# Split passes for a second layer's keys and values, a reordered first layer, a moved wait of the weights' queue, and last rows by TensorE

### What does this kernel compute?

```python
# T = 256 tokens, D = 1024, 2 layers, all in float32
mem_n = rmsnorm(mem, mem_norm_g)
for i in range(2):
    proj = rmsnorm(h, norm_mix_g[i]) @ w_in[i]          # conv input | SSM input | gates g_a, g_b
    # branch A: GLU, causal depthwise conv (512 channels, 31 taps), layernorm, silu, @ w_conv_pw
    # branch B: 32 groups of 16 channels drive a 64-dim complex diagonal scan, gelu, GLU by w_ssm_glu
    h = h + (g_a * y_a + g_b * y_b) @ w_out[i]
    q = (rmsnorm(h, norm_xattn_g[i]) @ w_q[i])
    k, v = split(mem_n @ w_kv[i])                        # 256 x 1024 each
    h = h + (softmax(q k^T / 16) v) @ w_o[i]             # 4 heads
    hn = rmsnorm(h, norm_ffn_g[i])
    h = h + (swiglu(hn) if i == 0 else top_2_of_8_experts(hn))   # experts: 1024 -> 2 x 3584 -> 1024
out = rmsnorm(h, final_norm_g)
```

### Which lines change?

Four things are changed.

- Second layer: both value blocks and the first two of four key chunks are made of three split passes, with high and low parts of the memory (`mem_hi`, `mem_lo`) and of these weights. The order of the mixer is changed.
- First layer: one of four convolution channel groups is computed by TensorE as 31 products with diagonal matrices, which ScalarE builds. The rotations (`turns`) come earlier, and the order of products, state sums and low parts is changed.
- Experts: the wait of the weights' queue for the scattered rows moves from ahead of the fourth chunk to the first use of the rows. Four halves, not six, are split ahead over the loop's edge.
- Last rows: the last expert's rows are no longer stored. The other rows are gathered during the last expert, weighted and added by GpSimd; the last expert's output is weighted and placed by a product with a 128x128 matrix for each token tile.

```diff
-CONV_DVE = CT_
+CONV_DVE = (CT_ - 1, CT_)
+CONV_PE = CT_ - 1
+CV_PARTS = (0, 16, TAPS)
 ...
-                add([("v", l, n, t) for t in range(TT)], [(("a", "w_kv", l, D + BLK * n, c), False, None) for c in range(2)])
+                add([("v", l, n, t) for t in range(TT)],
+                    [(("a", "w_kv", l, D + BLK * n, c), item in MEM_SPLIT[l], "dve") for c in range(2)])
 ...
-                add([("k", l, n, i)], [(("c", "w_kv", l, BLK * n + 256 * i), False, None)])
+                add([("k", l, n, i)], [(("c", "w_kv", l, BLK * n + 256 * i), item in MEM_SPLIT[l], "dve")])
 ...
 MIX = ([("us",), ("memT",), ("ct",), ("v", 0), ("gx", 0), ("kt", 0), ("v", 1), ("gx", 1), ("kt", 1), ("k", 0, 0), ("k", 0, 1),
-        ("gx", 2), ("kt", 2), ("k", 1, 0), ("k", 1, 1), ("gx", 3), ("kt", 3), ("gt", 0), ("inj",), ("gt", 1), ("gt", 2), ("y",),
-        ("gt", 3), ("yT",), ("zg", 0), ("za", 0), ("mean",), ("zg", 1), ("var",), ("za", 1), ("rs",), ("ln",),
+        ("gx", 2), ("kt", 2), ("k", 1, 0), ("k", 1, 1), ("gx", 3), ("kt", 3), ("inj", 0), ("gt", 0), ("inj", 1), ("gt", 1),
+        ("cv", 0), ("gt", 2), ("y",), ("cv", 1), ("yT",), ("gt", 3), ("zg", 0), ("za", 0), ("mean",), ("zg", 1), ("var",),
+        ("rs",), ("za", 1), ("ln",),
         ("ya", 0), ("ya", 1)],
-       [("us",), ("v", 0), ("inj",), ("v", 1), ("k", 0, 0), ("k", 0, 1), ("gt", 0), ("y",), ("k", 1, 0), ("k", 1, 1), ("yT",),
-        ("gt", 1), ("mean",), ("gt", 2), ("var",), ("gt", 3), ("rs",), ("zg", 0), ("ln",), ("za", 0), ("zg", 1), ("za", 1),
+       [("us",), ("v", 0), ("v", 1), ("k", 0, 0), ("k", 0, 1), ("inj", 0), ("inj", 1), ("gt", 0), ("gt", 1), ("y",),
+        ("k", 1, 0), ("k", 1, 1),
+        ("gt", 2), ("yT",), ("gt", 3), ("mean",), ("zg", 0), ("var",), ("za", 0), ("rs",), ("zg", 1), ("ln",), ("za", 1),
         ("ya", 0), ("ya", 1)])
+MEM_SPLIT = ((), (("v", 0), ("v", 1), ("k", 0, 0), ("k", 0, 1)))
 ...
-            def first_experts(self, u0=0, u1=HSLOTS):
+            def first_experts(self, u0=0, u1=AHEAD_H):
 ...
             def expert_rows(it):
 
+                sp.wait_ge(slots_filled, 16 * 2 * TT)
                 sp.wait_ge(ga_done, it * 2 + 2)
                 sp.dma_start(xgt, rows[it + 2]).then_inc(xgt_loaded, 16)
                 sp.wait_ge(ye_ready, it * 4 + 1)
                 sp.dma_start(rows[it], ye).then_inc(ye_stored, 16)
-
-            def last_rows(it):
-
-                sp.wait_ge(ye_ready, it * 4 + 1)
-                sp.wait_ge(ye_stored, it * 16)
-                sp.dma_start(rows[it], ye).then_inc(ye_last, 16)
 ...
             sp.wait_ge(mm_done, AT[("oT", L - 1, H - 1)] + 1)
             for c in range(SPLITS):
                 expert_chunk(0, 0, c)
-            sp.wait_ge(slots_filled, 16 * 2 * TT)
             all_experts(0)
             sp.wait_ge(over_ready, 1)
             most = sp.value_load(over[0:1, 0:1], min_val=0, max_val=T)
             with sp.If(most > P):
                 all_experts(NE)
-                last_rows(2 * NE)
+                sp.wait_ge(e_loaded[SPLITS - 1], 2 * NE * (32 * EC // RAW_E) + 32)
             with sp.Else():
-                last_rows(NE)
+                sp.wait_ge(e_loaded[SPLITS - 1], NE * (32 * EC // RAW_E) + 32)
 ...
-                        token_major([("v", l, item[1], t) for t in range(TT)], memT, None, KD)
+                        if item in MEM_SPLIT[l]:
+                            pe.wait_ge(mem_lo_ready, 1)
+                            token_major([("v", l, item[1], t) for t in range(TT)], mem_hi, mem_lo, KD)
+                        else:
+                            token_major([("v", l, item[1], t) for t in range(TT)], memT, None, KD)
                     elif kind == "k":
-                        channel_major([("k", l, item[1], item[2])], memT, None)
+                        split_ = item in MEM_SPLIT[l]
+                        channel_major([("k", l, item[1], item[2])], mem_hi if split_ else memT, mem_lo if split_ else None)
 ...
+                    elif kind == "cv":
+                        if item[1] == 0:
+                            pe.wait_ge(upad_ready, 1)
+                        pe.wait_ge(diag_ready, CV_PARTS[item[1] + 1])
+                        for k in range(CV_PARTS[item[1]], CV_PARTS[item[1] + 1]):
+                            ins = pe.matmul(ps[:, 7, 0:T], diag[k], upad[:, CONV_PE, k:k + T], start=(k == 0),
+                                            stop=(k == TAPS - 1))
+                        ins.then_inc(cv_done, 1)
 ...
+            last = [bank(len(PLAN) + len(RAT) + k) for k in range(2 * TT)]
+            pe.wait_ge(gated_ready, 1)
+            for t in range(TT):
+                ins = pe.transpose(last[3][:, t * P:(t + 1) * P], pickg[:, t, :], ident[:, :])
+            ins.then_inc(gT_done, 1)
+            pe.wait_ge(gT_ready, 1)
+            pe.wait_ge(ye_final, 1)
+            for t in range(TT):
+                for n in range(2):
+                    pe.matmul(last[2 * t + n], gT[:, t, :], ye[:, n * BLK:(n + 1) * BLK], start=True,
+                              stop=True).then_inc(last_done, 1)
 ...
+            def diagonals(part):
+                for k in range(CV_PARTS[part], CV_PARTS[part + 1]):
+                    w = taps[:, 0, k * CT_ + CONV_PE:k * CT_ + CONV_PE + 1]
+                    nc.scalar.activation(diag[k], ident[:, :], ACT.Copy, scale=w).then_inc(diag_ready, 1)
 ...
+                if l == 1:
+                    nc.scalar.activation(flat(mem_hi), flat(memT), ACT.Copy).then_inc(mem_hi_ready, 1)
 ...
+                        if (l, n) == (0, 0):
+                            act.wait_ge(gq_stored, 64)
+                            act.wait_ge(tq_stored, 64)
+                            diagonals(0)
+                    elif kind == "cv" and item[1] == 0:
+                        act.wait_ge(cv_done, 1)
+                        diagonals(1)
 ...
-                        split.upto(("rs", l))
+                        split.upto(("rs", l) if l == 0 else ("za", l, 1, 1))
 ...
+                if l == 0:
+                    V.sem_inc(upad_ready, 1)
+                else:
+                    note(mem_hi_ready, 1)
+                    V.tensor_tensor(flat(mem_lo), flat(memT), flat(mem_hi).bitcast(F32), ALU.subtract).then_inc(mem_lo_ready, 1)
+                    link(V.memset(hs[:, :, :, 0:1], 0.0))
 ...
+                    if l == 0:
+                        dve.wait_ge(cv_done, 2)
+                        link(V.tensor_scalar(conv[:, CONV_PE, :], ps[:, 7, 0:T],
+                                             cols[:, 0, ROW_CB + CONV_PE:ROW_CB + CONV_PE + 1], None, ALU.add))
 ...
                 if l == 0:
-                    dve.wait_ge(powers_ready, 1)
+                    dve.wait_ge(powers_ready, 2)
+                    turns(V, steps.by, settle, 0, (2, 4, 8))
                     for q in range(4):
                         if q > 0:
                             t_close(0, q - 1)
                         x_powers(0, q)
                         c_powers(0, q)
-                        if q < 3:
+                        if q == 0:
+                            turns(V, steps.by, settle, 0, (16,))
+                        elif q == 1:
+                            turns(V, steps.by, settle, 0, (32,))
+                        elif q == 2:
+                            link(V.memset(hs[:, :, :, 0:1], 0.0))
                             conv_taps(10)
                     low(0, 0)
                     low(0, 1)
                     t_close(0, 3)
-                    dve.wait_ge(powers_ready, 2)
                     decays()
+                    states(0, (1, 0))
+                    low(1, 1)
                     dve.wait_ge(gq_stored, 64)
                     dve.wait_ge(cq_stored, 64)
                     dve.wait_ge(tq_stored, 64)
-                    turns(V, steps.by, settle, 0, (2, 4, 8, 16, 32))
-                    low(1, 0)
-                    states(0, (1, 1))
-                    low(2, 0)
-                    states(1, (2, 1))
-                    low(3, 0)
-                    conv_taps(20)
-                    low(3, 1)
+                    states(1, (2, 0))
+                    low(2, 1)
+                    conv_taps(36)
                     to_tokens(0)
                     to_tokens(1)
-                    conv_taps(20)
-                    split.to(splits_before(TRUNK.bound[("zg", l, 0, 1)]))
+                    low(3, 0)
+                    low(3, 1)
                     for i in range(2):
                         y_low(i)
+                    split.to(splits_before(TRUNK.bound[("zg", l, 0, 1)]))
+                    conv_taps(20)
+                    split.to(splits_before(TRUNK.bound[("zg", l, 1, 1)]))
                     conv_done()
+                    center()
+                    split.to(splits_before(TRUNK.bound[("za", l, 1, 1)]))
                     glu(0)
-                    center()
                     variance()
                     scaled()
-                    swished()
```

(124 more changed lines are left out.)

28 lines of the change are left out of this document (16 added, 12 removed).

### Where does the old version spend its time?

One profiled execution on the slowest core, in us unless ns is written; L12 is line 12 of the kernel. 1 busy time (PEld: TensorE's weight loads), 2 busy tenths in 40 slices (PEclk: granted clock), 3 DMA queues, 4 the chain that ended last, 5 costly groups with the idle time before them and its releaser, 6 DMA issues.

```text
span 1925.1 us, 25837 instructions
## 1 busy us (share of the span) xinstructions
PE 1774.7 (92%) x8443; PEld 1474.7 (77%) x8443; DVE 1517.3 (79%) x1850; ACT 1126.2 (58%) x1266; POOL 83.0 (4%) x165
## 2 busy tenths in 40 slices
PE   6997668989998999889699999999999999999994
PEld 6586557878887788677588888888888888888883
DVE  5778775576867686654489998999989899999996
ACT  5232324353444124443387888878788787887884
POOL 4010001010101000010200000000000000000001
PEclk9998888999998999999799999999999999999997
DMA  7363434367764446442399999999999999999994
GB/s 233 117 234 132 153 109 142 109 208 241 279 202 154 151 169 227 153 154 88 143 410 404 394 392 376 390 375 373 394 364 399 372 378 399 358 393 381 380 393 152
DMA packets 193949, 523.37 MB, mean 272 GB/s; under 512 B 9400, under 2 KB 56904, under 8 KB 192600
## 3 DMA queue, kind: packets, MB, share of 16 engines
q1 hardware_dynamic: 185600, 495.48, 69.4%
q0 software_dynamic: 7280, 25.73, 3.8%
q10 hardware_dynamic: 1000, 1.27, 0.3%
HBM read 495.19 MB, written 27.26 MB: 271 GB/s over the span
## 4 chain that ended last, share of the span: by engine, by line
PE 81%; DVE 10%; issue 3%; DMA 3%; ACT 3%; POOL 1%; ACTq 0%; DVEq 0%; POOLq 0%; SPq 0%
PE ps L819 22%; PE ps L821 22%; PE ps L820 22%; PE ps L855 3%; PE ps L875 3%; DVE w_lo L685 2%; DVE arena L565 2%; PE ps L1177 1%; PE ps L822 1%; PE ps L823 1%; PE ps L824 1%; ACT w_hi L682 1%; DMA ring<-in_w_in 1%; PE ps L934 1%; PE ps L1071 1%
## 5 line engine op out<-in xcount | busy, mean ns | idle before, releaser
L819 PE MATMUL ps<-w_hi,x_hi 128*128 128x512 f32 x1296 | 514.9, 397 | 41.8 <-DVE w_lo L685 19.4
L820 PE MATMUL ps<-w_lo,x_hi 128*128 128x512 f32 x1296 | 509.4, 393 | 0.0
L821 PE MATMUL ps<-w_hi,x_lo 128*128 128x512 f32 x1296 | 509.2, 393 | 0.0
L706 DVE TENSOR_TENSOR w_lo<-ring,w_hi 128x1024 fp32r<-128x1024 f32 x294 | 340.5, 1221 | 9.8 <-DVE a_lo L2215 5.3
L685 DVE TENSOR_TENSOR w_lo<-ring,w_hi 128x2048 fp32r<-128x2048 f32 x97 | 221.8, 2292 | 128.0 <-ACT w_hi L682 124.7
L819 PEld LDWEIGHTS ps<-w_hi,x_hi 128*128 128x128 f32 x1296 | 246.4, 190 | 96.5 <-issue 19.2
L819 PE MATMUL ps<-w_hi,a_hi 128*128 128x512 f32 x696 | 278.3, 400 | 22.8 <-DVE a_lo L1925 9.4
L703 ACT ACTIVATE w_hi<-ring 128x1024 fp32r<-128x1024 f32 x288 | 286.5, 1056 | 21.6 <-PE ps L821 19.0
L682 ACT ACTIVATE w_hi<-ring 128x2048 fp32r<-128x2048 f32 x97 | 185.5, 1915 | 191.6 <-PE ps L821 119.1
L821 PEld LDWEIGHTS ps<-w_hi,x_lo 128*128 128x128 f32 x1296 | 246.2, 190 | 52.3
L820 PEld LDWEIGHTS ps<-w_lo,x_hi 128*128 128x128 f32 x1296 | 246.8, 190 | 50.2
(11 more groups left out here) (295 smaller groups left out, 1861.0 us busy)
## 6 DMA issues: line engine op xcount, KB each, us to landing
ring<-in_moe_w_gate_up SPq DMA_DIRECT2D x107, 1024.0 KB
trigT<-in_moe_w_gate_up SPq DMA_DIRECT2D x64, 1024.0 KB
ring<-in_moe_w_down SPq DMA_DIRECT2D x40, 1024.0 KB
v<-in_moe_w_gate_up SPq DMA_DIRECT2D x32, 1024.0 KB
trigT<-in_moe_w_down SPq DMA_DIRECT2D x32, 1024.0 KB
ring<-in_w_in SPq DMA_DIRECT2D x28, 1024.0 KB
memT<-in_moe_w_gate_up SPq DMA_DIRECT2D x24, 1024.0 KB
memT<-in_moe_w_down SPq DMA_DIRECT2D x24, 1024.0 KB
```

The source lines that it names most:

```text
L706: self.eng.tensor_tensor(lo, src, hi.bitcast(F32), ALU.subtract).then_inc(low_done[self.who], 1)
L819: pe.matmul(o, hi, w_h, start=start, stop=False)
L820: pe.matmul(o, hi, w_l, start=False, stop=False)
L821: return pe.matmul(o, lo, w_h, start=False, stop=stop)
```

### What were the times without the change?

| | |
|---|---|
| time, median of 3 runs | 1923.78 us (1922.18 to 1924.81) |
| profiled execution: time, span | 1926.96 us, 1925.1 us |
| busy: PE, DVE, ACT, POOL | 1774.7 us (92%), 1517.3 us (79%), 1126.2 us (58%), 83.0 us (4%) |
| chain that ended last | PE 81%, DVE 10%, issue 3%, DMA 3%, ACT 3%, POOL 1% |
| memory traffic | 523.37 MB, mean 272 GB/s |

### Did it help?

New time over old: 0.9831, so faster.

The changed kernel takes 1890.48 us (median of 4 runs, 1889.41 to 1893.66) against 1923.37 us before (4 runs, 1922.18 to 1924.81). The ratio is 0.9831, with a 95% interval of 0.9814 to 0.9848: 32.9 us faster. The two profiled executions have spans of 1925.1 and 1888.4 us, 36.7 us apart, a little more than the medians, as the profiled run before lay above its own median.

A forecast was written before the change was run, and what follows sets the result against it. The prediction asked at four places which engine's wait ends last: experts' start -16 us, tail -8, second layer -8, first layer -18. Sum -50 us, about 1874 us, range 1856 to 1894.

The forecast's parts named there:

- First layer, booked at -18 us: First layer, 140 to 320 us: a quarter of TensorE's idle and slow time should come back, -18 us.
- Second layer, booked at -8 us: Second layer: split passes give about 10 us back, VectorE takes on some 16 us more work; booked at -8 us.
- Start of the experts, booked at -16 us: Experts' start: TensorE's 12.7 us idle and about 4 us more go, less 1 us for fewer halves split ahead: -16 us.
- the second stall and the slow clock: Experts' start: a second stall and the slow clock behind it, about 4 us more to win beyond the 12.7 us.
- Tail, booked at -8 us: Kernel's end: store (3.57 us), gather (5.77 us), its issue and sums give way to four plain products and adds, -8 us.
- The way to no gain: Both layers: VectorE becomes the bound, 30 us of new stalls in each, some 1930 us; slower was given 3%.

### Why was the prediction right or wrong?

The prediction was 1874 us, with a range of 1856 to 1894 us; 1890.5 us is inside it, near its upper end. The direction was right; a gain of 50 us was forecast and 32.9 us came (36.7 us between the two profiled executions, which the shares below add up to).

**What made the kernel faster.** The first layer's mixer, above all: its last stage begins at 270.6 us and not 293.6 us, 22.9 of the 36.7 us. TensorE was waiting there for VectorE. With all of the first layer's mixer put back alone, 20.9 us were lost again by the time routing began; with only the fourth convolution channel group put back on VectorE, in the new order, 13.9 us by that point, and TensorE's wait for the taps rose from 2.1 to 13.6 us. So the channel made about two thirds of this part, and the order of the work the rest: the waits of TensorE on low parts of weights fell from 18.1 to 5.7 us, and were 7.1 us with the channel alone put back. The next largest part is the start of the experts, 10.4 us, but the last expert took 8.6 us of it back. Then come the shorter tail (6.8 us) and the second mixer (6.4 us). The moved wait of the weights' queue and the last rows by TensorE were not put back alone; their parts are read from the traces before and after.

**First layer, booked at -18 us: right in mechanism, 22.9 us measured.** The prediction took a quarter of TensorE's idle and slow time, a choice that no row bears out; that it came within 5 us is in part luck. The 31 taps alone brought 11 to 15 us by the kernels compared, where their own time on VectorE was put at 12 us, and their products went into TensorE's idle time (62 matmul records, 30 of them in 6.7 us, so an estimated 14 us in all). The mean granted clock from 140 to 320 us rose from 0.86 to 0.94, and was 0.87 with the channel alone put back. Whether the regained clock adds to the taps' own time is not shown, as this stage scatters by up to 3 us between runs.

**Second layer, booked at -8 us: 6.4 us measured, as the difference of two numbers that the prediction had not seen apart.** It expected 10 us from three split passes in place of plain ones, and VectorE's extra work to cost 2. With the plain products put back alone, the mixer became 11.9 us longer: the splits brought all of that, and VectorE's 22 us of extra work in this stretch cost nothing that can be seen. What gave 5.4 us back was the new order: with plain products it takes 212.9 us, the old order 207.5 us. Why the new order is longer is open.

**Start of the experts, booked at -16 us: this step failed in its size.** It added to the idle 12.7 us "about 4 us more for the second stall and the slow clock". There was no second stall of TensorE: from 905 to 1900 us the kernel before has one wait on a low part, 12.7 us, once, and TensorE then ran without a pause; the listing of the longest pieces of the chain leaves out most of the pieces from 968 to 978 us, which can look like a stall. The slow clock behind the wait was about 2.2 us (granted clock 0.50 from 956.7 to 961.4 us, 1.00 from 962 us on). And 1 us was booked for going from six to four halves ahead, where TensorE ran dry for 3.7 us, with 1.3 us of slow matmuls behind it, because VectorE makes small sums and loads a register before it gets to the fifth half-chunk of weights. The gain here is 12.7 + 2.2 - 3.7 - 1.3, about 10 us, and 10.4 us from routing to the second expert. With six halves ahead the wait was 1.4 us, and this start 2.9 us shorter.

**The last expert: 8.6 us that the prediction left out.** It gave no cost to the gathered rows' sums on GpSimd. But VectorE is busy for 91% of the time there, as its low parts take 1.2 of every 1.36 us, and GpSimd's eight operations made some of them take 2.0 to 3.4 us. TensorE waited four times, 6.1 us in all. With the sums moved to VectorE behind the loop and the gather left in place, these waits were gone, the stage was 8.5 us shorter and the kernel took 1885.75 us, 4.7 us less by the medians. In another profiled run with the same code the last expert lost 6.7 us and not 8.6, so the loss varies. This and the start of the experts, 8.6 and 5.6 us, are more than the whole shortfall of 13 us between the profiled executions; the first layer made up a part of it. The Trainium skill, in "SBUF — State Buffer", section "Who interferes with whom", states that a VectorE instruction with two inputs in SBUF contends with a GpSimd instruction that reads SBUF, and that the pair of ports they share is an exclusive lock. The trace agrees for GpSimd's additions: a low part that started 0.3 us into an addition of 2.65 us took 3.4 us instead of 1.2 us and ended about 1.0 us after it. For GpSimd's multiplications it does not show a lock over the whole instruction: within one of 4.03 us a low part of 1.22 us ran at its usual length, and the next took 2.05 us. VectorE's additions with one input in PSUM stayed at 0.68 us.

**Tail, booked at -8 us: 6.8 us measured.** The store (3.57 us) and the gather (5.77 us) are off the end. The products took 4.84 us at a mean granted clock of 0.58, after TensorE had been idle for 5.9 us.

**The way to no gain** that the prediction named, VectorE as the new bound in both layers, did not happen: TensorE's waits on low parts fell from 18.1 to 5.7 us in the first layer, and in the second they were 1.8 us with the splits and 3.2 us without.

### What carries over to other kernels?

Where one engine's waits alternate with another's, moving a whole job off the engine that is waited for (here 31 taps) can be worth all of its own time, if the engine that takes it over was idle. An idle engine is no free place for work if its instructions block the busy one: here eight GpSimd operations on SBUF beside a VectorE that needs 90% of its time cost 6.7 to 8.6 us, and four operations behind the loop 1.6 us. A stall in a listing of longest pieces is to be looked up in the view of waits before it is booked.

### What did the runs show of the hardware?

- **A stop of some 4 us at a loop's edge, with packets on the instruction queue, came and went with code ahead of the loop.** With the convolution channel back on VectorE and no line of the experts changed, ScalarE stood still for 3.84 to 4.21 us at each of seven loop edges and 23 packets went over the instruction queue from 1050 to 1640 us; in the changed kernel there were no such stops and no packets. TensorE lost 1.0 to 1.4 us at each edge, and the experts took 9.7 us more. With the whole first layer put back it was the same (25 packets, 11.5 us more in the experts). The Trainium skill, in "Runtime: NRT & Kernel Launch", section "Instruction fetch mechanics", states that a branch to code outside the two pages held on the engine forces a fetch of the page first; the packets and stops agree with that, while which page the loop's head lies in was not tried by itself. For anyone who compares kernels this matters: these two runs overstate what the first layer's work is worth by some 10 us, and only the stages in the trace show it.
- **Filling more places ahead does not hide such a stop.** With six halves ahead and not four, that kernel took 1913.5 us and not 1914.3 us; ScalarE wrote the two more halves ahead of the edge and stood still there for 3.97 to 4.81 us.
- **Split passes are cheaper than plain float32 ones here.** One value block took 13.73 us plain. Replacing two of them and two key chunks shortened the second mixer by 11.9 us, more than the 10 us that the prediction had worked out from 219 ns a matmul.
